# The value projection of two layers as seven block products in place of eight, with the block sums on GpSimd and VectorE

### What is the reference?

```python
for l in range(DEPTH):
    h = x @ w_in[l]                         # x is 256x1024
    (hg_q, hg_f, hg_i, hg_gate, mla_cq, mla_ckv, mla_kr, mla_gate,
     mem_q, mem_gate) = jnp.split(h, IN_OFFSETS, axis=-1)
    # hg_i is 256x1024; its weights are columns 2048 to 3071 of w_in[l]
    y_hg = _hgrn2_group(hg_q, hg_f, hg_i, lower_bounds[l], hgrn_out_norm[l])
    y_mla = _mla_group(...)
    y_mem = _memory_group(...)
    y = jnp.concatenate([y_hg * jax.nn.silu(hg_gate), ...], axis=-1)
    x = _layernorm(DEEPNORM_ALPHA * x + y @ w_out[l], ln_g[l], ln_b[l])
```

### What does the change do?

The 256x1024 input and the 1024x1024 value weights are each split two by two. Seven block products (tasks J1 to J7, each of 128x512 by 512x512) take the place of eight. GpSimd makes four sums of the 128x512 blocks of x ahead of the third piece of each layer, three sums of the 512x512 weight blocks (in place, in the ring) ahead of the fifth piece and one ahead of the sixth. VectorE makes seven sums of 128x512 blocks of the result, ScalarE one copy. The weight unit MV moves to where I1 stood, and I1 and I0 are loaded one behind the other.

```diff
 PE_ORDER, both layers
-            P1 L05 Y1 LD AD I0a P2 LD L06 LD S4 S5 P3 I0b Y2 AD Y3 AD P4 MV Y4 L07 P5 G0a L08 LD Y5 LD AD G0b MQ LD
-            AD HO0 S6 HO1 HN0 L11 GEa AD P6 S7 GEb S8 HN1 L12 LD I1 Y6 L13 P7 P8 S9 L14 Y7 G1a G1b P9 Y8 AD L15 LD L16
+            P1 L05 Y1 LD AD J3 J1 P2 LD L06 LD S4 S5 P3 J5 J2 Y2 AD Y3 AD P4 J6 J7 Y4 L07 P5 J4 G0a L08 LD Y5 LD AD G0b MQ LD
+            AD HO0 S6 HO1 HN0 L11 GEa AD P6 S7 GEb S8 HN1 L12 LD MV Y6 L13 P7 P8 S9 L14 Y7 G1a G1b P9 Y8 AD L15 LD L16
 DVE_ORDER
-    Db04 Y0 L04 P1 Db05 Da07 S3 Db06 Y1 AD L05 P2 P3 L06 S4 P4 S5 Y2 AD P5 Db07 Y3 Da08 AD Y4 Db08 L07 Y5 L08
+    Db04 Y0 L04 P1 Db05 Da07 S3 Db06 Y1 AD L05 P2 P3 L06 S4 P4 S5 JC Y2 AD P5 Db07 Y3 Da08 AD JU JV Y4 Db08 L07 JW Y5 L08
 GpSimd
+            def sums_of_blocks(l):
...
+                do(g.tensor_tensor(s1, x21, x22, ALU.add))
+                do(g.tensor_tensor(s2, s1, x11, ALU.subtract))
+                do(g.tensor_tensor(s3, x11, x21, ALU.subtract))
+                do(g.tensor_tensor(s4, x12, s2, ALU.subtract), "x_sums")
+
+            def sums_of_values(l, last):
+
+                w11, w12, w21, w22 = value_blocks(l)
+                if last:
+                    pool.wait_ge(sem("j_product2"), l + 1)
+                    do(g.tensor_tensor(w21, w21, w22, ALU.subtract), "j_weights4")
+                    return
+                for name in ("I1", "I0"):
+                    n = UNIT[l, name]
+                    pool.wait_ge(sem(f"ring_load{n % RING}"), ring_loads(n))
+                do(g.tensor_tensor(w12, w12, w11, ALU.subtract), "j_weights1")
+                pool.wait_ge(sem("j_product3"), l + 1)
+                do(g.tensor_tensor(w22, w22, w12, ALU.subtract), "j_weights2")
+                pool.wait_ge(sem("j_product1"), l + 1)
+                do(g.tensor_tensor(w11, w22, w11, ALU.subtract), "j_weights3")
+
             pool.wait_ge(sem("silu_c"), 1)
             for j in range(N_MOD_PIECES):
+                l, piece = j // (N_MOD_PIECES // DEPTH), j % (N_MOD_PIECES // DEPTH)
+                if piece == 2:
+                    sums_of_blocks(l)
+                if piece == 4:
+                    sums_of_values(l, False)
+                if piece == 5:
+                    sums_of_values(l, True)
                 pool.wait_ge(sem("mod_load"), 16 * (j + 1))
 TensorE
+            def values_product(l, task):
...
+                k = int(task[1])
+                if k == 3:
+                    loaded(l, "I1")
+                    pe.wait_ge(sem("pj_free0"), BIG[l, "J"][0])
+                    pe.wait_ge(sem("x_sums"), l + 1)
+                elif k == 1:
+                    loaded(l, "I0")
+                elif k == 5:
+                    pe.wait_ge(sem("pj_free1"), BIG[l, "J"][1])
+                    pe.wait_ge(sem("j_weights1"), l + 1)
+                elif k == 6:
+                    pe.wait_ge(sem("j_weights2"), l + 1)
+                    pe.wait_ge(sem("j_copied1"), l + 1)
+                elif k == 7:
+                    pe.wait_ge(sem("j_weights3"), l + 1)
+                    pe.wait_ge(sem("j_seen2"), l + 1)
+                elif k == 4:
+                    pe.wait_ge(sem("j_weights4"), l + 1)
+                    pe.wait_ge(sem("j_seen6"), l + 1)
+                rows, w, dst = {3: (s4, w22, a1), 1: (x11, w11, a0), 5: (s1, w12, b0), 2: (x12, w21, b1),
+                                6: (s2, w22, a0), 7: (s3, w11, b1), 4: (x22, w21, a0)}[k]
+                for c in range(DC // 2):
+                    ins = nc.tensor.matmul(dst, rows[:, c, :], w[:, c, :], start=(c == 0), stop=(c == DC // 2 - 1))
 VectorE
+                        if task == "JC":
...
+                            do(v.tensor_tensor(c11, c22, pj[1][:, COLS:], ALU.add), "j_seen2")
+                        elif task == "JU":
+                            unit_done(dve, l, "I1")
+                            do(v.tensor_tensor(c21, c22, pj[0][:, 0:COLS], ALU.add), "j_seen6")
+                            do(v.tensor_tensor(c12, c21, pj[1][:, 0:COLS], ALU.add))
+                        elif task == "JV":
+                            dve.wait_ge(sem("j_product7"), l + 1)
+                            do(v.tensor_tensor(c22, c12, pj[1][:, COLS:], ALU.add))
+                            do(v.tensor_tensor(c21, c21, pj[1][:, COLS:], ALU.add), "pj_free1", BIG[l, "J"][1] + 1)
+                            do(v.tensor_tensor(c12, c12, pj[0][:, COLS:], ALU.add))
+                        else:
+                            unit_done(dve, l, "I0")
+                            do(v.tensor_tensor(c21, c21, pj[0][:, 0:COLS], ALU.add), "pj_free0", BIG[l, "J"][0] + 1)
+                            dve.sem_inc(sem("hv_ready"), 2)
 ScalarE (the copies of I0 and I1 go)
+                    elif task == "JA":
+                        act.wait_ge(sem("j_product1"), l + 1)
+                        do(a.copy(hv[:, 1, COLS:], pj[0][:, 0:COLS]), "j_copied1")
```

More of the change, by code:

```diff
@@ L73 @@
 ACT_HEAD = ["MK", "X MK"]
-ACT_ORDER = """C VEC N FP0 Q0 UQ KR UK UV Le01 S0 Le02 S1 Le03 P0 GM S2 Le04 Le05 P1 S3 Le06 P2 P3 S4 Q1 Le07 S5 P4 MV
-    I0 Le08 P5 FP1 G0 Le11 Le12 MQ HO0 S6 HN0 HO1 Le13 S7 P6 Le14 S8 GE HN1 P7 P8 I1 Le15 S9 Le16 P9 Le17 G1
+ACT_ORDER = """C VEC N FP0 Q0 UQ KR UK UV Le01 S0 Le02 S1 Le03 P0 GM S2 Le04 Le05 P1 S3 Q1 Le06 JA P2 P3 S4 Le07 S5 P4
+    Le08 P5 FP1 G0 Le11 Le12 MQ HO0 S6 HN0 HO1 Le13 S7 P6 Le14 S8 GE HN1 MV P7 P8 Le15 S9 Le16 P9 Le17 G1
     Le18 HO2 HN2 HO3 HN3 LN"""
@@ L116, in unit_of @@
 def unit_of(task):
+    if task in ("J3", "J1"):
+        return {"J3": "I1", "J1": "I0"}[task]
     known = task[:2] in ONE_SLOT or output_unit(task[:2])
@@ L167, in big_uses @@
             turn = 0
+        elif name == "I1":
+            out[l, "J"] = tuple(uses)
+            uses = [uses[0] + 1, uses[1] + 1]
+            turn = 1
+        elif name == "I0":
+            pass
         elif name in ONE_SLOT or name == "C":
@@ L338, in build @@
         home = sb("home", [P, DC * COLS])
-        level_mask = home[:, 0:7 * P // 4].bitcast(u8).rearrange("p (m t) -> p m t", m=7)
+        sums_of_x = home[:, 0:16 * P].rearrange("p (k c t) -> p k c t", k=4, c=4)
+        level_mask = home[:, 16 * P:16 * P + 7 * P // 4].bitcast(u8).rearrange("p (m t) -> p m t", m=7)
         causal = sb("causal", [P, TT, T])
@@ L491, in up_weights, with value_blocks, x_blocks @@
                     w[:, UQ_W + 512:UQ_W + 1024])
+        def value_blocks(l):
+            return [ring[:, UNIT[l, name] % RING, :].rearrange("p (c n) -> p c n", c=DC)[:, half:half + DC // 2, :]
+                    for half in (0, DC // 2) for name in ("I0", "I1")]
+        def x_blocks():
+            return [xT[:, half:half + DC // 2, t * P:(t + 1) * P] for t in range(TT) for half in (0, DC // 2)]
         def ring_loads(n):
@@ L632, in _ @@
             do = steps(pool, "pool_step")
+            def sums_of_blocks(l):
+                x11, x12, x21, x22 = x_blocks()
+                s1, s2, s3, s4 = [sums_of_x[:, k, :, :] for k in range(4)]
+                if l:
+                    after(pool, "xT_ready", l - 1, 3)
+                    unit_done(pool, l - 1, "I0")
+                else:
+                    pool.wait_ge(sem("xT_load"), 16)
+                do(g.tensor_tensor(s1, x21, x22, ALU.add))
[16 more added lines that the diff above has]
+                do(g.tensor_tensor(w11, w22, w11, ALU.subtract), "j_weights3")
             pool.wait_ge(sem("silu_c"), 1)
             for j in range(N_MOD_PIECES):
+                l, piece = j // (N_MOD_PIECES // DEPTH), j % (N_MOD_PIECES // DEPTH)
[5 more added lines that the diff above has]
+                    sums_of_values(l, True)
                 pool.wait_ge(sem("mod_load"), 16 * (j + 1))
@@ L869, in attention_values @@
                 last(ins)
+            def values_product(l, task):
+                x11, x12, x21, x22 = x_blocks()
+                w11, w12, w21, w22 = value_blocks(l)
+                s1, s2, s3, s4 = [sums_of_x[:, k, :, :] for k in range(4)]
+                a0, a1, b0, b1 = [pj[s][:, half * COLS:(half + 1) * COLS] for s in range(2) for half in range(2)]
+                k = int(task[1])
[21 more added lines that the diff above has]
+                    ins = nc.tensor.matmul(dst, rows[:, c, :], w[:, c, :], start=(c == 0), stop=(c == DC // 2 - 1))
+                if k in (6, 4):
+                    last(ins, "unit_done")
+                elif k != 5:
+                    last(ins, f"j_product{k}")
             def level(l, g, m):
@@ L940, in _ @@
                         channel_major(l, name, xT, COLS, part)
-                    elif name in ("I0", "I1"):
-                        token_major(l, name, xT, part)
+                    elif task[0] == "J":
+                        values_product(l, task)
                     elif name == "MK":
@@ L1707, in _ @@
                             do(v.tensor_tensor_scan(sums[:, n * P:(n + 1) * P], seg, seg, 0.0, ALU.add, ALU.bypass))
+                    elif task[0] == "J":
```

(10 more changed lines are left out.)

### What does the profiler show before the change?

One profiled execution on the slowest core, in us unless ns is written; L12 is line 12 of the kernel. 1 busy time (PEld: TensorE's weight loads), 2 busy tenths in 40 slices (PEclk: granted clock), 3 DMA queues, 4 the chain that ended last, 5 costly groups with the idle time before them and its releaser, 6 DMA issues.

```text
span 1391.2 us, 17185 instructions
## 1 busy us (share of the span) xinstructions
PE 1270.6 (91%) x6328; PEld 784.6 (56%) x6328; DVE 812.6 (58%) x1694; ACT 436.0 (31%) x1065; POOL 652.6 (47%) x647
## 2 busy tenths in 40 slices
PE   9999999999999999999999999988787877887786
PEld 8887686648887686549655565633333333333232
DVE  0776377441566287352357774869988654444445
ACT  1533344111334334222234443333323232222223
POOL 0556667431646667432204455445444545445550
PEclk9999999999999999999999999999998989999999
DMA  9544335546444344647449999999999999999995
GB/s 373 214 167 167 136 119 216 203 160 222 157 167 183 122 160 175 247 147 269 164 174 415 421 372 421 410 422 421 421 420 422 420 422 420 421 421 421 421 420 244
DMA packets 54061, 406.77 MB, mean 292 GB/s; under 512 B 6213, under 2 KB 8666, under 8 KB 11610
## 3 DMA queue, kind: packets, MB, share of 16 engines
q0 software_dynamic: 37184, 268.45, 46.6%
q1 hardware_dynamic: 15706, 136.18, 25.5%
q10 hardware_dynamic: 1088, 1.05, 0.4%
HBM read 403.53 MB, written 1.07 MB: 291 GB/s over the span
## 4 chain that ended last, share of the span: by engine, by line
PE 35%; DMA 20%; DVE 8%; ACT 2%; issue 1%; POOL 0%; DVEq 0%; ACTq 0%; POOLq 0%
PE bank L1181 13%; DMA kM<-in_peer_uv,vM 8%; PE pj L746 7%; PE pj L782 5%; PE pj L1044 4%; PE pj L761 3%; DMA qM<-in_peer_uv,vM 3%; DMA b<-in_peer_uv,vM 2%; DMA yT<-in_peer_uv,vM 2%; DMA more_rows<-in_peer_uv,vM 2%; DMA ring<-in_peer_uv,vM 2%; DVE ring L2001 1%; DVE kM L2001 1%; ACT rope L1417 1%; PE bank L706 0%
## 5 line engine op out<-in xcount | busy, mean ns | idle before, releaser
L746 PE MATMUL pj<-xT,ring 128*128 128x256 f32 (+1 forms) x1568 | 318.4, 363 | 0.9 <-ACT hv L1351 0.4
L746 PEld LDWEIGHTS pj<-xT,ring 128*128 128x128 f32 x1568 | 276.6, 190 | 36.5 <-issue 2.6
L642 POOL TENSOR_SCALAR more_rows<-more_rows,lbt 128x256 f32<-128x256 f32 x168 | 175.7, 1046 | 16.4
L681 POOL DMA_INDIRECT ring<-in_peer_uv,vM x100 | 114.1, 1141 | 123.8 <-PE bank L1181 110.3
L2001 DVE SCALAR_TENSOR_TENSOR ring<-ring,memT 128x1024 f32<-128x1024 f32 x101 | 122.2, 1225 | 76.8 <-DMA ring<-in_peer_uv,vM 72.6
L1415 ACT ACTIVATE rope<-vM 128x1 f32<-128x1 f32 (+2 forms) x112 | 22.6, 202 | 382.0 <-DVE ring L2001 146.8
L782 PE MATMUL pj<-ring,yT 128*128 128x512 f32 x320 | 140.8, 594 | 0.0
L640 POOL TENSOR_SCALAR mod_part<-more_rows,lbt 128x256 f32<-128x256 f32 x24 | 23.8, 991 | 246.0 <-issue 121.0
L643 POOL TENSOR_TENSOR mod_part<-mod_part,more_rows 128x256 f32<-128x256 f32 x168 | 127.1, 756 | 14.0
L1181 PE MATMUL bank<-ring,tri 128*128 128x512 f32 x212 | 103.1, 631 | 24.0 <-ACT tri L1423 20.2
L1181 PE MATMUL bank<-ring,causal 128*128 128x512 f32 x188 | 90.3, 625 | 11.0 <-ACT causal L1423 11.0
(11 more groups left out here) (399 smaller groups left out, 2093.0 us busy)
## 6 DMA issues: line engine op xcount, KB each, us to landing
ring<-in_units SPq DMA_DIRECT2D x42, 2048.0 KB, 9.5
more_rows<-in_w_ada SPq DMA_DIRECT2D x24, 1024.0 KB, 4.9
ring<-in_units SPq DMA_DIRECT2D x2, 1536.0 KB, 7.7
home<-in_units SPq DMA_DIRECT2D x1, 2048.0 KB, 14.3
ring<-in_peer_uv,vM POOLq DMA_INDIRECT x100, 26.7
memT<-in_mem SPq DMA_DIRECT2D x2, 512.0 KB, 5.4
ring<-in_units SPq DMA_DIRECT2D x1, 1024.0 KB, 9.2
xT<-in_x_turned SPq DMA_DIRECT2D x1, 1024.0 KB, 11.1
```

Of the source, the lines that this page charges most:

```text
L642: do(g.tensor_scalar(mod_w[:, c, :], mod_w[:, c, :], silu_c[:, c:c + 1], None, ALU.mult))
L681: pool.indirect_dma_start(row_slot[k], None, d["peer_uv_2"], bass.IndirectOffsetOnAxis(ap=expert[:, t, j:j + 1], axis=0))\
L746: ins = nc.tensor.matmul(pj[s][0:n, 2 * m + first:2 * m + stop], ring[:, slot, at:at + n], act[:, c, first:stop], start=(c == 0), stop=(c ...
```

### How long did it take before?

| | before |
|---|---|
| median of three runs | 1394.65 us |
| profiled execution | 1393.01 us, span 1391.2 us |
| TensorE busy | 1270.6 us (91%) |
| VectorE busy | 812.6 us (58%) |
| ScalarE busy | 436.0 us (31%) |
| GpSimd busy | 652.6 us (47%) |
| mean granted clock of TensorE | 0.974 |

### Did it help?

The edit cost 2.8% of the run time.

The changed kernel takes 1433.18 us (median of four runs, 1432.61 to 1434.82) against 1395.09 us for the kernel before, timed beside it: 38.1 us slower, ratio 1.0275, 95% interval 1.0257 to 1.0293.

A forecast was written before the change was run, and what follows sets the result against it. The prediction took GpSimd's chain to bound both layers: 9 us of unhidden sums and about 6 us of late load make about 15 us a layer, 30 us in all, with the products' saving taken back; 1425 us, range 1409 to 1438.

The forecast's parts named there:

- GpSimd's chain: Modulation pieces and block sums on GpSimd: claimed to set each layer's length, about 15 us longer in each, 30 us in all.
- the two terms: On GpSimd, per layer: 9 us of block sums left unhidden, and about 6 us from the fourth piece's late load.
- What TensorE leaves out is time won, 3.5 us a layer: TensorE, busy almost without a gap in both layers: seven of eight block products win 3.5 us a layer, 7 us in all.
- Three sums of 4.7 us, with 5 of their 14.1 us hidden in a wait for a load: GpSimd ahead of the fifth piece: three 128x2048 sums take 14.1 us, the load wait hides 5 us, 9 us stay.
- The fourth piece, loaded behind value unit I0, comes 6 us late: Load queue: the value unit's load goes ahead of the fourth piece's, so that piece and all behind come about 6 us later.
- Without the load's delay the change costs 18 us: Both layers, case without the fourth piece's late load: the sum is 18 us and the time 1413 us.
- AD4 holds TensorE for about 15 us a layer: TensorE at the fifth piece's product, left in its place in the order: held by GpSimd about 15 us a layer.
- VectorE's additions stay off the path: VectorE: its seven 128x512 additions a layer were claimed to stay off the path.

### Why was the prediction right, and where it was short?

**The outcome and its cause.** The change took 3.5 us of matrix products out of each layer and came out 38.1 us slower, 1433.2 us against 1395.1. The main cause is GpSimd's chain of modulation pieces, which already set the pace of the layers together with TensorE: before the change TensorE waited 0.43 us for the fifth piece. The change puts long sums and a late load into that chain, and the product that TensorE makes of the fifth piece (task AD4) comes 17.1 us later in the first layer. The same four sums per layer, added to the kernel before with nothing else changed, made it 16.1 us slower (1411.5 us); the changed kernel without them took 18.1 us less (1415.1 us). With the fourth piece's load put back ahead of value unit I0's the changed kernel took 8.9 us less (1424.3 us). A third link shows only when one of these is taken away: the sums are made in place, so GpSimd must wait until the products J3 and J1 have read the weights. Without the sums and with the load put back the kernel took 1414.2 us as long as that wait was kept, and 1398.8 us without it, 34.4 us less than the changed kernel. So all but 3.7 us of the 38.1 us lie in GpSimd's chain and in what it does to the engines beside it.

**The forecast of 1425 us was 8 us short**, inside its range (1409 to 1438). Its mechanism, GpSimd's chain, is the one that the runs show, but its split between sums and load isn't. That the two terms could simply be added is partly luck: in the changed kernel the late load hides the wait for J3 and J1, and GpSimd works without a gap from 118.5 us to the end of the fifth piece.

**What TensorE leaves out is time won, 3.5 us a layer.** The size is right: a block product took 3.5 us at full clock, and there is one fewer in each layer. That it can be won is not. Without the weight sums, the late load and the wait for products, so with GpSimd's chain nearly as it was, the kernel was still 0.3% slower than before (1398.8 us). In that kernel TensorE's idle time of 2.1 and 1.9 us ahead of J3 and J3's lower clock (5.37 us in place of 3.60) had already used up the 3.5 us, for which the prediction has no term, and the eighth piece's product (AD7) then still waited 1.7 and 0.7 us for GpSimd. The prediction said that the chain takes the gain back; the chain does stand there as a limit, but the larger part went in TensorE's own idle time and clock.

**Three sums of 4.7 us, with 5 of their 14.1 us hidden in a wait for a load.** They took 4.50, 4.84 and 4.86 us, and the fifth piece started 14.5 us after the fourth had ended, in place of 5.0. Right within 0.5 us, because the price per element was taken from a long sum of the same engine. The row of short sums (0.72 us for 256 columns) would have given 5.8 us each.

**The fourth piece, loaded behind value unit I0, comes 6 us late.** It came 7.6 us late in the first layer (start at 118.5 against 111.3 us, in a trace that runs 0.4 us ahead there) and 8.0 us in the second (449.1 against 421.6 us, in a trace that runs 19.6 us behind). This term was mis-sized by 1.6 to 2 us a layer.

**Without the load's delay the change costs 18 us.** This step fails: with the load put back the kernel took 29 us more than before (1424.3 us). The prediction took the chain to be GpSimd's alone. Its sums in place wait for J3 and J1, which wait for TensorE's turn and for a PSUM buffer (where TensorE's products land) and run at times at the lower clock; with the load early GpSimd stood for 2.4 and 3.4 us ahead of its second sum. The diff shows this wait in two lines.

**AD4 holds TensorE for about 15 us a layer.** AD4, the product of the fifth piece, came 17.1 us late in the first layer, but it waited 7.9 us in the first layer and 9.7 us in the second. The rest of the delay had been used up before AD4, in the first layer by waits that the prediction has no term for: 2.1 us ahead of J3, which needs the PSUM buffer that ScalarE empties of weight unit Q1 (the copy ended at 128.25 us, J3 began at 128.35 us), 1.8 and 2.6 us for VectorE, and 3.3 us of lower clock in J3 and J5. Ahead of AD4 these are free, since AD4 waits for GpSimd in any case. With AD4 moved behind the product J4 the kernel took 1435.5 us: the waits only changed their names. This is the general lesson of the case: a wait's length on the page isn't its price.

**VectorE's additions stay off the path.** The additions do (0.69 us each; TensorE nowhere waits for one). What was missed is that GpSimd's long sums hold VectorE's other work. VectorE's normalisation before the change, then in the changed kernel:

```profile
132.89 0.69 DVE L1676 TENSOR_TENSOR sm<-sm,stat 128x512 f32<-128x512 f32 x1
```

```profile
133.74 5.04 DVE L1762 TENSOR_TENSOR sm<-sm,stat 128x512 f32<-128x512 f32 x1
...
139.01 4.68 DVE L1762 TENSOR_TENSOR sm<-sm,stat 128x512 f32<-128x512 f32 x1
```

The first began 0.01 us after a sum of 4.50 us and ended 0.55 us after it; the second, under the next sum, likewise. The Trainium skill, "SBUF — State Buffer", section "Who interferes with whom", says that VectorE's operations with two inputs in SBUF and GpSimd's that read SBUF share one port, held for the whole instruction; this trace agrees, with 5.04 us in place of 0.69 us. It cost little here, as TensorE's waits for VectorE (4.3 us a layer) lie ahead of AD4, which waits in any case.

**What comes behind AD7.** From AD7 to the last modulation product of the layer the changed kernel is 1.9 us longer in the first layer and 3.1 us in the second; 1.2 us of it in each layer is the attention product that now follows straight on weight unit MV and waits for ScalarE's copy of it. Before, MV came long ahead of its reader. The diff's move of MV had no term in the prediction. These 5.0 us, and the 17.7 and 18.9 us by which AD7 comes later within the two layers, make up the 41.5 us of the traces.

What stays open: the changed kernel with its sums moved to other memory, so that they needn't wait for J3 and J1, wasn't run, nor one that shows how much of the 16.1 us VectorE's being held would cost by itself.

### What carries over to other kernels?

Where two engines meet without slack at several points of a schedule, work moved from one to the other isn't free on either side: read the waits at every meeting point (here AD4 0.43 us, the eighth piece's end 0.4 us ahead of AD7) and cost the receiving engine's chain first, the sender's saving last. Follow every new wait in the diff through both engines, above all those that guard an update in place, because they close a loop; and look at which load now stands ahead of which in a queue that is served in order. Before a wait is mended, ask what the next wait behind it is: moving AD4 away turned 17.6 us of its waiting into other waits and won no time.

### What did the runs show of the hardware?

TensorE's clock fell after some short waits and not after others. Windows of the changed kernel around J3 and J1 (us; then busy time of PE, PEld, DVE, ACT, POOL; granted clock of TensorE; DMA share; GB/s):

```profile
126.20:128.30 2.10, 0.01 (x2) 0.00 (x0) 0.00 (x0) 1.99 (x5) 1.92 (x3) 0.96 0.00 0
128.35:130.00 1.65, 1.65 (x2) 0.81 (x3) 0.47 (x1) 1.06 (x1) 1.47 (x3) 0.50 0.00 0
130.00:132.00 2.00, 2.00 (x4) 0.86 (x3) 1.75 (x5) 0.00 (x0) 1.82 (x3) 0.61 0.00 0
132.00:133.50 1.50, 1.50 (x5) 0.62 (x4) 1.36 (x2) 0.00 (x0) 1.42 (x2) 1.00 0.00 0
```

After 2.1 us without work the clock stands at 0.50, 1.2 of 2.4 GHz, and is back at 1.00 by 132 us; J3 took 5.25 us, J1 right behind it 3.60 us. The two levels are those that the Trainium skill gives in "TensorE: Matmul & The Clock Gate", section "What's actually happening", and the row at 0.50 agrees. Ahead of J5 TensorE had waited 2.56 us in the first layer and J5 took 5.29 us; in the second layer it had waited 2.57 us and J5 took 3.60 us. J3 too can go either way: in the kernel with AD4 moved it took 3.67 us after the same wait:

```profile
128.72 3.67 PE L954 MATMUL pj<-ring,home 128*128 128x512 f32 x8 [2.14 <-issue]
```

Over both layers of the changed kernel the products J3, J5, and J6 with J7 lost 8.5 us that way (5.25, 5.29 and 9.40 us, then 5.37, 3.60 and 8.09 us, against 3.60, 3.60 and 7.03 us at full clock), which is more than the 7.0 us of products taken out, though the 5.1 us lost in J3 and J5 lie ahead of AD4's wait. TensorE's busy time in the layers rose from 616.8 to 622.3 us. Before the change the mean granted clock from the start to the end of the two layers was 1.00, after it 0.97.

GpSimd's sum of 128x2048 took 4.50 us with two different inputs and, with both inputs and output the same tile, 3.9 us in a group of three (11.61 us) and 3.60 and 4.09 us alone.
